# A two-layer hybrid trunk step on one core: latent attention in units of two heads, norms joined to the projections, row products moved into the matrix loop

**Trace summary.** How to read it: one execution, slowest core, us unless ns; L and a number is a source line. 1 busy time by engine, 2 the same in 40 slices (tenths; PEclk the granted TensorE clock), 3 DMA queues, 4 the chain that set the end, 5 groups by cost and what they waited for, 6 DMA issues and landing times.

```text
span 4534.1 us, 54937 instructions
## 1 busy us (share of the span) xinstructions
PE 4230.7 (93%) x19751; PEld 3339.0 (74%) x19751; DVE 3040.5 (67%) x6271; ACT 1246.6 (27%) x1682; POOL 853.8 (19%) x546
## 2 busy tenths in 40 slices
PE   7986579899999998999999979999999998999999
PEld 1345255799888887888888555898888887888887
DVE  0116553699787876888886163799777876666665
ACT  0121121322333333322222121322333333222221
POOL 0000000000122223333333000000222223444433
PEclk9987689899999999999999979999999999999999
DMA  6210000233688888999995200233688889777775
GB/s 225 95 57 6 0 1 28 89 112 103 205 276 279 288 286 317 358 336 339 337 328 212 87 35 34 88 111 103 231 290 271 275 282 338 293 293 291 293 279 194
DMA packets 312955, 914.19 MB, mean 202 GB/s; under 512 B 20870, under 2 KB 151958, under 8 KB 273368
## 3 DMA queue, kind: packets, MB, share of 16 engines
q1 hardware_dynamic: 236248, 633.02, 40.0%
q0 software_dynamic: 75600, 274.94, 16.6%
q10 hardware_dynamic: 944, 4.17, 0.3%
HBM read 774.63 MB, written 137.41 MB: 201 GB/s over the span
## 4 chain that ended last, share of the span: by engine, by line
PE 86%; DVE 8%; DMA 2%; issue 2%; ACT 1%; DVEq 0%; ACTq 0%
PE bank L837 15%; PE pair L837 15%; PE bank L766 14%; PE pair L766 14%; PE bank L432 5%; PE bank L781 5%; PE bank L752 3%; PE bank L822 3%; PE pair L822 2%; PE bank L368 2%; DMA cond_row<-in_rows_u,vecs 1%; PE pair L533 1%; PE pair L790 1%; PE bank L590 1%; PE pair L709 1%
## 5 line engine op out<-in xcount | busy, mean ns | idle before, releaser
L1378 POOL DMA_INDIRECT hT<-in_rows_v,vecs x256 | 550.3, 2150 | 803.2 <-DVE hT L1998 787.0
L1378 POOL DMA_INDIRECT ring<-in_rows_u,vecs x192 | 215.3, 1122 | 1445.4 <-DVE vecs L1937 724.8
L1839 DVE TENSOR_TENSOR u_lo<-ring,u_hi 128x1024 fp32r<-128x1024 f32 x256 | 313.1, 1224 | 233.8 <-ACT u_hi L1039 229.1
L837 PE MATMUL bank<-v_hi,act_hi 128*128 128x512 f32 x1024 | 400.4, 391 | 19.6 <-DVE v_lo L1859 19.6
L766 PE MATMUL pair<-h_hi,u_hi 128*128 128x512 f32 x1024 | 407.9, 398 | 9.8 <-DVE u_lo L1839 9.8
L766 PE MATMUL bank<-h_hi,u_hi 128*128 128x512 f32 x1024 | 406.8, 397 | 5.2 <-DVE u_lo L1839 5.2
L1053 ACT ACTIVATE act_hi<-arena 128x1024 fp32r<-128x1024 f32 x128 | 129.1, 1052 | 995.6 <-PE pair L837 941.8
L766 PE MATMUL pair<-h_lo,u_hi 128*128 128x512 f32 x1024 | 401.0, 392 | 0.0
L766 PE MATMUL pair<-h_hi,u_lo 128*128 128x512 f32 x1024 | 400.9, 392 | 0.0
L837 PE MATMUL bank<-v_lo,act_hi 128*128 128x512 f32 x1024 | 400.0, 391 | 0.0
L766 PE MATMUL bank<-h_hi,u_lo 128*128 128x512 f32 x1024 | 399.3, 390 | 0.7 <-issue 0.7
(11 more groups left out here) (335 smaller groups left out, 7846.3 us busy)
## 6 DMA issues: line engine op xcount, KB each, us to landing
ring<-in_peer_u SPq DMA_DIRECT2D x256, 512.0 KB, 3.9
ring<-in_peer_v SPq DMA_DIRECT2D x124, 1024.0 KB, 6.3
spilled<-gate SPq DMA_DIRECT2D x128, 512.0 KB, 5.1
routing<-arena SPq DMA_DIRECT2D x32, 2048.0 KB, 13.2
arena<-routing SPq DMA_DIRECT2D x64, 1024.0 KB, 8.1
arena<-spilled SPq DMA_DIRECT2D x64, 1024.0 KB, 5.0
ring<-in_w_ada SPq DMA_DIRECT2D x12, 2048.0 KB, 7.7
gate<-in_w_next SPq DMA_DIRECT2D x24, 1024.0 KB, 7.2
```

The lines of the kernel that those rows point to most:

```text
L837: last = mm(value_banks[m], R(w[b][:, j, P * t:P * (t + 1)]), R(v[b][:, D * j + 512 * half:D * j + 512 * half + 512]), start=(first and j ...
L1378: pool.indirect_dma_start(rows[k % 4], None, a[f"{table}{l}"], bass.IndirectOffsetOnAxis(ap=row_idx[:, k:k + 1], axis=0)).then_inc(sem[f"r ...
L1839: tt(R(u_lo[b][:, :]), u_raw[b], u_hi[b][:, :], ALU.subtract).then_inc(sem["u_split"], 1)
```

**Old kernel.**

| what | value |
|---|---|
| median of 3 runs | 4543.59 us (4542.7 to 4548.3) |
| profiled execution, its own time | 4536.08 us |
| its span | 4534.1 us |
| PE busy | 4230.7 us, 93% |
| DVE busy | 3040.5 us, 67% |
| ACT busy | 1246.6 us, 27% |
| POOL busy | 853.8 us, 19% |

**Task.**

```
x = x + gate0 * mixer(modulate(x, g0, shift0, scale0))
x = x + gate1 * peer_ffn(modulate(x, g1, shift1, scale1))
modulate(x, g, shift, scale) = rms_norm(x, g) * (1 + scale) + shift
```

```
c_kv = rms_norm(ckv_raw, g_ckv)
qb = rms_norm((rms_norm(cq, g_cq) @ w_uq) as 8 heads of 64 + 64, g_qn)
k_nope = (c_kv @ w_uk) as 8 heads of 64;   v = (c_kv @ w_uv) as 8 heads of 64
k = rms_norm([k_nope, k_rope for every head], g_kn)
latent tokens: rotate the last 64 of q and k by position; keys = own 512 + 128 cached
context tokens: own 128 keys only
out = [gla, softmax(q k^T / sqrt(128)) v] @ w_out
```

**Patch.**

1. **Latent attention, layer 0.** The squares of the ten latents become ten activations on ACT with one root ahead of the gates, and the scaling (`latents(t)`) two per GLA tile on DVE; `key_ropes` squares, weighs and rotates the rotary keys of all six key tiles at once in GLA tile 3. All key and value products move to PE beside the GLA's end: three key tiles while DVE scans, three between the state products. ACT copies and squares them; one root serves all 48 tile-head pairs, the key gain is folded into the query gain, and the six key tiles are weighed in turn in two buffers. Queries go in the order of tiles 1, 2, 3, 4, 0. Heads go two at a time (20 units, four per tile); DVE builds diag(1/sum) of both heads (`weigh`), PE multiplies the probabilities by it, which turns and divides them in one, and the product with the values comes out transposed, so that ACT copies it straight into hT. The five steps of a next tile's queries are spread over units of the tile before.
2. **Norm behind the projection.** In both layers wq and u of the first two are loaded and split during the out-projection; each tile is summed, rooted and scaled (`prepare`, five xn buffers) when its x is complete, and turned inside the projection's second half; the first half of the first query product stands before the last tile's turning. The second half of w_out goes into a ring slot of its own, loaded when the heads are done.
3. **First norms.** Layer 0's tiles are scaled ahead of ada; layer 1's are summed, rooted and scaled inside layer 0's last additions.
4. **Row dots.** All 128 dots are in the matrix loop, 32 per turn; their gelu follows expert 120's.
5. **Tail.** Routing and activations are loaded ahead of u of experts 126 and 127, the v halves between and behind them; `make_act` comes ahead of the last split; the first values wait for all gelu but the last two, and their last two blocks for those.

The diff, cut to its core:

```diff
@@ PE, GLA's end @@
-                pe.wait_ge(*me.due("s_ready"))
-                for t in range(NT):
+                turn_latent(0)
+                for kt in range(3):
+                    keys_and_values(kt)
+                pe.wait_ge(*me.due("s_ready"))
+                from_state(0)
+                from_state(1)
+                for t in range(2, NT):
+                    keys_and_values(t + 1)
+                    from_state(t)
@@ PE, units @@
+            for i in range(1, NT):
+                for name, u in (("turn_latent", 4 * i - 7), ("products", 4 * i - 6), ("weigh", 4 * i - 5),
+                                ("rotate", 4 * i - 4), ("turn", 4 * i - 3)):
+                    query_steps.setdefault(max(u, -1), []).append((name, i))
+                def turn(u):
+                    i, qt, j = mla_units[u]
+                    pe.wait_ge(*me.due("turn_ready"))
...
+                                last = mm(out[:, to:to + P], probs[u % 2][:, h, P * k:P * (k + 1)], mla_turned_by[:, h, :],
+                                          start=True, stop=True)
...
+                def product(u):
...
+                            last = mm(out[64 * r:64 * r + 64, 0:P], vals[kt][:, 64 * h:64 * h + 64], pT[:, k, r, :],
+                                      start=(k == 0), stop=(k == len(tiles) - 1))
...
+                for u in range(len(mla_units)):
+                    turn(u)
+                    if u + 2 < len(mla_units):
+                        scores(u + 2)
+                    product(u)
+                    for step in query_steps.get(u, ()):
+                        query_step(*step)
@@ ACT, GLA @@
+                for n, at in enumerate((CKV0, CQ0)):
+                    for t in range(NT):
+                        link(do(latent_junk, pe_[:, t, at:at + 256], ACT.Square, accum_out=stat[:, 50 + NT * n + t:51 + NT * n + t]))
+                give(do(stat[:, 50:60], stat[:, 50:60], ACT.Sqrt, bias=eps, scale=1.0 / 256), "std_ready")
...
+                for kt in range(3):
+                    keys_and_values(kt)
                 for t in range(NT):
+                    if t < 3:
+                        keys_and_values(t + 3)
                     root(4, 8)
@@ DVE, latent attention @@
+                dve.wait_ge(sem["kn_ready"], 6)
+                link(V.tensor_reduce(k_root[:, 0:40], kn_sq5.rearrange("p (m n) -> p m n", n=64), AX.X, ALU.add))
...
+                query_step("products", 0)
+                inverse_root(k_root)
+                for kt in range(6):
...
+                    tt(k3[:, :, 0:64], kn[kt].rearrange("p (h n) -> p h n", h=NH), r3, ALU.mult)
+                    give(tt(k3[:, :, 64:128], bc(krr[:, kt], NH, 1), r3, ALU.mult), "k_ready")
+                query_step("weigh", 0)
+                query_step("rotate", 0)
...
+                def weigh(u):
...
+                    link(V.reciprocal(own, own))
+                    give(tt(mla_turned_by, bc(ident, 2, 1), bc(own, P, 2), ALU.mult), "turn_ready")
@@ PE, out-projection @@
                         last.then_inc(sem["d_full"], 1)
+                        if n and t >= 2:
+                            turn_norm(t - 2, 1)
                     slot_done()
+                turn_norm(NT - 2, 1)
...
+                query_half(0, 0)
+                turn_norm(NT - 1, 1)
@@ DVE, out-projection @@
+                        if n == 0 and t in (3, 4):
+                            split_wq(l, t - 3)
+                            split_u(t - 3, n0 + t - 3)
...
                             give(ins, "x_done")
+                            if t >= 1:
+                                prepare(t - 1)
+                            if t >= 2:
+                                evac_norm(1, t - 2)
+                prepare(NT - 1)
+                for t in (NT - 2, NT - 1):
+                    evac_norm(1, t)
@@ SP, before retrieve @@
-                after(*freed[per_layer[l] - 2])
+                load_wq(0)
+                load_wq(1)
                 load_u(0, 0)
                 load_u(1, 1)
                 after(*freed[per_layer[l] - 1])
-                load_wq(0)
-                load_wq(1)
@@ DVE, matrix loop and tail @@
-                            if m % 8 != 7:
-                                d = m - m // 8
-                                dot(l, d % 4, i * BODY_DOTS + d, row_dots[:, d:d + 1])
+                            dot(l, m % 4, i * BODY_JOBS + m, row_dots[:, m:m + 1])
...
-                for n, count in zip(range(TAIL + 2, NEXP), TAIL_DOTS):
+                for n in range(TAIL + 2, NEXP):
+                    if n == NEXP - 1:
+                        make_act(v0)
                     split_block(n)
-                    for _ in range(count):
-                        dot(l, d % 4, d, row_act[:, d:d + 1])
-                        d += 1
-                assert d == P
-                make_act(v0)
@@ SP, tail @@
-                for n in range(TAIL, TAIL + N_U):
+                for n in (TAIL, TAIL + 1):
                     load_next_u(n % N_U, n)
...
                 load_act(0)
-                for half in range(2):
-                    load_v(0, half, first_raw)
+                load_next_u((TAIL + 2) % N_U, TAIL + 2)
+                load_v(0, 0, first_raw)
+                load_next_u((TAIL + 3) % N_U, TAIL + 3)
+                load_v(0, 1, first_raw)
@@ PE, combine @@
                     for m in range(8):
+                        if first and m >= 6:
+                            pe.wait_ge(sem["gelu_done"], n_gelu + m - 7)
...
-                pe.wait_ge(sem["gelu_done"], N_U + NEXP * (l + 1))
+                pe.wait_ge(sem["gelu_done"], n_gelu - 2)
```

More of the change, by code:

```diff
@@ L971, in mla, with query_step @@
             def mla():
-                root(2 * NT, 50)
-                me.after("out_state", 64)
-                copy_a(vals[:, 0, :])
+                def query_step(name, i):
+                    if name == "turn_latent":
+                        copy_a(ckvT[0], 256)
+                    elif name == "products":
+                        root(8, 24)
+                    elif name == "turn":
+                        for g in range(2):
+                            copy_a(qT[i % 2][:, 512 * g:512 * g + 512])
@@ L982, in mla, with soften @@
-                for qt in range(NT):
-                    for g in range(2):
-                        copy_a(qT[:, 512 * g:512 * g + 512])
-                    n = P if qt == 0 else 5 * P
-                    def soften(h):
+                query_step("turn", 0)
+                for step in query_steps[-1]:
+                    query_step(*step)
+                head = [0]
+                def soften(u):
+                    i, qt, j = mla_units[u]
+                    n = P * len(key_tiles(qt))
+                    for r in range(2):
+                        h = 2 * j + r
@@ L1620, in copy_ckvT, with latents @@
[L1620 to L1622 removed]
+            def latents(t):
+                if t == 0:
+                    inverse_root(stat[:, 50:60])
+                parts = [(kt, CKV0, S_CKV, kt) for kt in range(NT)] + [(qt, CQ0, S_CQ, NT + qt) for qt in query_tiles]
+                for tile, at, gain, col in parts[2 * t:2 * t + 2]:
+                    src = pe_[:, tile, at:at + 256]
+                    give(stt(src, src, stat[:, 50 + col:51 + col], vecs[:, gain:gain + 256], ALU.mult, ALU.mult),
+                         "ckv_ready")
@@ L1660, in queries, with query_step @@
-                def queries(qt, part):
-                    if part == 0:
-                        copy_ckvT()
-                    elif part < 3:
-                        out = take_d()
-                        give(V.tensor_copy(qk[:, 512 * (part - 1):512 * part], out[:, :]), "d_free")
-                    elif part == 3:
+                k_root6 = k_root.rearrange("p (t h) -> p t h", t=6)
+                def query_step(name, i):
+                    if name == "products":
+                        if i:
+                            me.after("a_full", marks[("query", i - 1)]["a_full"])
+                        for half in range(2):
+                            out = take_d()
+                            give(V.tensor_copy(qk[:, 512 * half:512 * half + 512], out[:, :]), "d_free")
```

673 lines of the change are left out of this document (345 added, 328 removed).

**Predicted.** PE, busy 93% of the span, bounds the kernel, so time comes only where it isn't full or runs slower. -99 - 21.8 - 5.3 - 27 = -153 from 4536.1 gives 4383, set at 4385 for a median; range 4350 to 4428.

**Effect.** The edit saved 2.9% of the run time.

The changed kernel took 4414.78 us in the median of four runs (4391.68 to 4420.15) against 4543.15 for the kernel before beside it: a ratio of 0.9709, 95% interval 0.967 to 0.9748. The forecast was 4385, 4350 to 4428. The first profiled execution took 4420.15 us (span 4418.0), 115.9 less than the profiled execution before.

What follows compares the result with a forecast made beforehand.

Steps and rivals of the forecast that it cites:

- -99: Layer 0's latent attention: the out-projection starts at 639 us instead of 737.8.
- can give back: Attention units: value products loading 64 weight columns and streaming 128 save up to 0.5 us per unit; 6.8 taken.
- Rival 1: Attention units stay at 1.2 GHz, 13.6 us of PE each; six of sixteen give +41, 4426 us; chance 0.12.
- I take the whole 4.3: GLA tile 3, layer 0: key_ropes' 18 small DVE instructions, 0.24 each, delay the scan's end by 4.3 us (bounds 0 and 4.3).
- for waits between the engines that DVE can't fill: Between GLA's end and the first attention units: 12 us of waits, bounds 2 and 20; units start 83 us after the scan.
- PE sets the pace: Attention units: DVE's 6.4 us and ACT's less lie under PE's 6.8 + 1.2; query steps add 5.0 a tile.
- rival 2: Attention units: DVE, ACT and PE wait for each other; 8.5 per unit, 3 lost per query step, +39, 4424; chance 0.12.
- -10.9 each: Second norm, each layer: out-projection's end to first expert, 6.8 + 18.9 = 25.7 us against 36.6 (bounds -5 and -16).
- with the first half of the queries inside it: Second norm: the 18.9 us chain of the last tiles after the projection hides the first query product's first half.
- forecast -13.6: Tail, per layer: first values start when the experts end, without waiting for a dot's row; 13.6 us saved (bounds -4 and -16).
- rival 5: Matrix loop: four more dots and gathers a turn make each expert wait for u_lo; at 1.2 us each, 4577; chance 0.04.
- rival 3: Tail and norm gain half, u 126 and 127 late, transposes stalling the projection: +25, 4410 us; chance 0.12.

Runs made afterwards that it cites:

- the second sitting: The unaltered changed kernel run again, five rounds and a second profile, beside the kernel before: 4396.35 us against 4539.10, ratio 0.969; profiled run 4393.8.

**Why the prediction held, step by step.**

**Attention.** -89 for -99. The unit was right: 6.5 for 6.8, at the full clock, and the 0.5 that the value products "can give back" came (1.95 us a unit for 2.4). Rival 1, units at the low clock, did not come. The step that failed is the scan's end, "I take the whole 4.3": key_ropes cost 8.7 there, twice what its instructions take, because PE stands meanwhile and does the last tile's products at the lower clock (9.6 us for 5.3). Its own 4.3 us were right by luck, 12 instructions of 0.36 in place of 18 of 0.24. A second step failed, the 12 us "for waits between the engines that DVE can't fill": the first product with the diagonal came 87 us behind the scan instead of 83. GLA's end took 34.2 us where 36.6 were taken, but from 450.8 to 503.9 DVE stood for some 20 us, the upper bound, with the longest wait ahead of the second tile's first query copy:

```profile
485.37 0.69 DVE L1755 COPY arena<-bank 128x512 f32<-128x512 f32 x1 [6.97 <-PE bank L608]
```

Query steps were mis-sized too, 10.5 for 5.0 a tile. "PE sets the pace" holds without them and not beside them, so the second half of rival 2 came, with some 5 us lost per tile's steps where it has 3, while its 8.5 for a unit did not. In the sum that was made up for by units 0.3 shorter, by four context units of 9 in place of 11 us in all, and by first units that needed no 4 for the clock. That 503.9 to 648.4 are 144.5, as forecast, is luck.

**Second norm.** -7 and -4 for -10.9 each. The growth of the projection was right in layer 0. The step that failed is the chain behind it, "with the first half of the queries inside it": on PE's queue that half stood ahead of the last tile, and 18.9 became 22.5; moved, it is 18.3. Why the projection of layer 1 grew by 3 more than layer 0's was not tried; 1.7 of it is the measure, as layer 0's took 70.6 us in the profiled execution before and 68.9 in that of the same kernel with its loop written out, like layer 1's in both.

**Between the layers.** The rows of the changed kernel that answer to the earlier trace rows:

```profile
2418.16 0.70 DVE x L2175
...
2429.53 2.84 PE bank L459 x6
```

From the last x add to the projection 11.4 us, 11.5 forecast.

**Tail.** The gelu of experts 120 and 125 and the first value product of the changed kernel, as in the earlier trace rows:

```profile
1681.11 0.60 ACT L1152 ACTIVATE gate<-bank 128x512 f32<-128x512 f32 x1 [3.97 <-PE bank L823]
...
1708.24 0.60 ACT L1152 ACTIVATE gate<-bank 128x512 f32<-128x512 f32 x1 [3.84 <-PE bank L823]
```

```profile
1718.92 0.39 PE L894 MATMUL bank<-v_hi,act_hi 128*128 128x512 f32 x1
```

5.43 per expert, and the values start with the gelu of expert 127 (1681.11 + 7 x 5.43 = 1719.1). From expert 120's gelu to the first values it was 51.7 us and is 37.8: -13.9, forecast -13.6. Layer 1 has some -14.5, and 6.9 more that are no merit of the change: the profiled execution before has one gap of 5.3 us at a jump there, and the 1.6 of the first forty experts.

**Row dots.** 0 in the loop, as forecast; rival 5 named the right place for a loss, the loop, and the wrong cause. That the first median, 4414.8, lies near rival 3's 4410 is chance: the norms did gain half, but the tail gained all, and the jumps made up the rest.

**What was not in the sum at all** is the jump. Of the 37 us between forecast and profile, 27 are its three gaps. Without them the profiled execution lies at 4393, as the second sitting's does (4393.8), 10 above the 4383 of the sum; that is what the scan's end and the waits ahead of the units cost. The norms' 10 are balanced by luck: layer 1's experts came out 8 better than forecast, 6.9 of it no merit of the change. What decides in which execution PE's code is gone at a jump is open: up to 1228 us, 7 ahead of the first stop, the same 41 blocks are fetched in both profiles, and the shift by 128 instructions met no gap to move.

**What to carry to other kernels.**

An engine whose queue is in order pays for the order of its own pieces: before work is put ahead of another piece "inside its wait", compare when each is ready (6.8 us of PE stood ahead of a tile ready 5 us earlier). Work moved into a stage that alternates between two engines costs its own time and then what the other engine's clock loses while it waits (4.3 and 4.2 us here); put it where its engine waits anyway. When times of one program fall into steps, look in two traces of it for the place that differs before explaining the change by it.

**What the runs showed of the hardware.**

A loop of PE, 137.7 us and about six blocks of 16 KB long (written out, it fetches a block every 23 us), jumps back 36 times in the six profiled executions that have it as a loop. At 32 of these jumps nothing is fetched; at four the code is fetched anew, three in layer 0 of the changed kernel's first profile and one in layer 1 of the kernel before. Such a fetch delays PE by 8.8 to 9.6 us in the changed kernel, of which it stands for 6.4 to 7.8, and by 5.3 at the one place of the kernel before. Behind the first of these stops the granted clock is 0.77 (1243.5 to 1250.5), where the loop runs at 1.00. Writing the loop out costs steady fetches (116 packets for 81) and no time.

In the last GLA tile of the written-out loop PE's granted clock was 0.99 from 360 to 389 us, at the end of which PE stood for 4.7. Its next 64 matmul records took 9.6 us at 0.53, close to the lower of its two levels, 1.2 GHz. Where it had stood for only 0.8 us, the same records took 5.3 at 1.00.
